# Down-projection weights read in 16 KB runs, and half of each pair's scatter moved into its last down group, in a DMA-fed mixture-of-experts block

### What does this kernel compute?

```python
def moe_ffn(h, router_w, router_b, w_gate_up, b_gate_up, w_down, b_down):
    t = h.reshape(B * S, D)                       # 256 x 1024
    top_vals, top_idx = lax.top_k((t @ router_w + router_b).astype(jnp.float32), TOP_K)
    combine = jnp.sum(jax.nn.one_hot(top_idx, N_EXPERTS) * jax.nn.softmax(top_vals)[..., None], axis=1)
    for e in range(N_EXPERTS):                    # w_gate_up[e] 1024 x 2048, w_down[e] 1024 x 1024
        gu = t @ w_gate_up[e] + b_gate_up[e]
        gate = jnp.minimum(gu[:, ::2], LIMIT); up = jnp.clip(gu[:, 1::2], -LIMIT, LIMIT)
        act = (up + 1.0) * gate * jax.nn.sigmoid(gate * ALPHA)
        out = out + combine[:, e:e + 1] * (act @ w_down[e] + b_down[e])
```

### Which lines change?

The down weights of an expert are read with four neighbouring rows to a partition (16 KB in one run) and no longer as two blocks with two rows (8 KB in one run) each; gate-up loads, whose row has 8 KB, stay as they are, two rows and 16 KB to a run. As this changes which row of the weight lies on which partition, the transposes of the activations take every fourth column: the four activation buffers are all kept (act_sb doubles), and four transposes go into one bank, twice, with one ScalarE copy each in place of four copies. All transposes of the activations now stand behind the gather's halves, those of the routing weights ahead of the last gate-up slice. And scatter_back of output columns 0 to 511 of a pair runs in the middle of its own last down group (that of Y[1]), with ScalarE's copy of Y[0] as its input; the scatter of columns 512 to 1023 stays in the next pair, behind the first gate-up slice.

```diff
-                return w[0, ...].rearrange("a (k p r) n -> p (a k) (r n)", p=P, r=2)
+                return w[0, ...].rearrange("a (p r) n -> p a (r n)", p=P)
...
-                def act_out(n):
-                    act.wait_ge(actT_mm, 4 * job + n + 1)
-                    if n == GU_BANKS - 1:
-                        act.wait_ge(onewT_mm, job + 1)
-                        nc.scalar.activation(onewT[:, :], Z[1][:, 2 * P:4 * P], ACT.Copy).then_inc(onewT_ready, 1)
-                    nc.scalar.activation(actT[:, 2 * n:2 * n + 2, :],
-                                         Z[n % 2][:, 0:2 * P].rearrange("p (b s) -> p b s", b=2),
+                def act_out(s):
+                    act.wait_ge(actT_mm, DN_SLICES * job + s + 1)
+                    nc.scalar.activation(actT[:, ROWS_DN * s:ROWS_DN * (s + 1), :],
+                                         Z[s][:, :].rearrange("p (b s) -> p b s", b=ROWS_DN),
                                          ACT.Copy).then_inc(actT_ready, 1)
+                act.wait_ge(onewT_mm, job + 1)
+                nc.scalar.activation(onewT[:, :], Y[1][:, 0:2 * P], ACT.Copy).then_inc(onewT_ready, 1)
                 sigmoid(0)
                 sigmoid(1)
+                sigmoid(2)
                 act_out(0)
-                sigmoid(2)
+                sigmoid(3)
                 act_out(1)
-                sigmoid(3)
-                act_out(2)
-                act_out(3)
...
             def scatter_back(job, d):
-                pe.wait_ge(y_ready[d], job)
+                pe.wait_ge(y_ready[d], job if d else job + 1)
                 if d == 0:
-                    pe.wait_ge(onewT_ready, job)
+                    pe.wait_ge(onewT_ready, job + 1)
+                    pe.wait_ge(actT_ready, DN_SLICES * (job + 1))
                 else:
                     pe.wait_ge(scat_read, 4 * job + TT)
...
                 for r in range(rows):
+                    if r == rows // 2 and between is not None:
+                        between()
                     for a in range(2):
...
-                    if s < N_OUT:
-                        if first:
-                            down_bias(s)
-                        else:
-                            scatter_back(job, s)
+                    if first and s < N_OUT:
+                        down_bias(s)
+                    elif s == 0:
+                        scatter_back(job, 1)
+                pe.wait_ge(onew_ready, job + 1)
+                if not first:
+                    pe.wait_ge(y_ready[1], job)
+                for t in range(TT):
+                    last = nc.tensor.transpose(Y[1][:, t * P:(t + 1) * P], onew[:, t, :], ident[:, :])
+                last.then_inc(onewT_mm, 1)
                 chunks(2 * (GU_SLICES - 1))
                 for n in range(GU_BANKS):
                     gate_up(GU_SLICES - 1, n).then_inc(slice_done, 1)
-                    if n >= 2:
-                        act_transpose(n - 2)
...
                 gather_half(0)
+                act_transposes(0)
                 gather_half(1)
-                act_transpose(2)
...
-                act_transpose(3)
+                act_transposes(1)
                 for s in range(DN_SLICES):
                     chunks(2 * (GU_SLICES + s))
...
-                        last = down(s, d)
+                        ends = s == DN_SLICES - 1
+                        last = down(s, d, (lambda: scatter_back(job, 0)) if ends and d == 1 else None)
...
-            for d in range(N_OUT):
-                scatter_back(n_jobs, d)
+            scatter_back(n_jobs, 1)
```

More of the change, by code:

```diff
@@ L170, in build @@
         y_sb = r_qb[:, 0:D]
-        act_sb = r_qb[:, D:D + CH].rearrange("p (n f) -> p n f", n=2)
+        act_sb = r_qb[:, D:2 * D].rearrange("p (s f) -> p s f", s=DN_SLICES)
         kT_b = sb("kT_b", [P, 2, SEQ])
@@ L382, in job_chunk @@
                     w, k0, rows = w_dn, (m // 2 - GU_SLICES) * ROWS_DN, ROWS_DN
-                return w[0, bass.ds(ex, 1), k0 * P:(k0 + rows) * P, :].rearrange("a (k p r) n -> p (a k) (r n)", p=P, r=2)
+                return w[0, bass.ds(ex, 1), k0 * P:(k0 + rows) * P, :].rearrange("a (p r) n -> p a (r n)", p=P)
             def load_extra(n):
@@ L427, in _ @@
                 for t in range(TT):
-                    sp.wait_ge(scat_read, 4 * n_jobs + 2 * d + t + 1)
+                    sp.wait_ge(scat_read, 4 * n_jobs + 2 * d + t + 1 if d else 4 * n_jobs + TT)
                     sp.dma_start(out[0, t * P:(t + 1) * P, d * CH:(d + 1) * CH],
@@ L1027, in _, with scatter_out @@
                                         ALU.mult).then_inc(xgT_ready, 1)
-            def scatter_out(job):
-                for d in range(N_OUT):
[L1032 to L1035, removed]
+            def scatter_out(n, d):
+                for t in range(TT):
+                    dve.wait_ge(scat_mm, n + t + 1)
+                    xs = xres[:, t, d * CH:(d + 1) * CH]
+                    nc.vector.tensor_tensor(xs, xs, Z[t][:, :], ALU.add).then_inc(scat_read, 1)
             def job_dve(job, pair):
@@ L1048, in swiglu @@
                     dve.wait_ge(sigm_ready, 4 * job + n + 1)
-                    if n >= 2:
-                        dve.wait_ge(actT_mm, 4 * job + n - 1)
-                    nc.vector.tensor_tensor(act_sb[:, n % 2, :], prod[:, n % 2, :], sigm[:, n % 2, :],
+                    nc.vector.tensor_tensor(act_sb[:, n // 2, 2 * P * (n % 2):2 * P * (n % 2 + 1)], prod[:, n % 2, :], sigm[:, n % 2, :],
                                             ALU.mult).then_inc(act_ready, 1)
-                scatter_out(job)
+                scatter_out(4 * job + TT, 1)
                 dve.wait_ge(oneh_ready, job + 1)
@@ L1071, in job_dve @@
                                             ALU.mult).then_inc(xgT_ready, 1)
+                scatter_out(4 * job + 2 * TT, 0)
+            scatter_out(0, 0)
             with dve.Fori(0, PAIRS) as i:
@@ L1080, in _ @@
                         job_dve(turn * PAIRS + i, i)
-            scatter_out(n_jobs)
+            scatter_out(4 * n_jobs + TT, 1)
         @block.tensor
@@ L1281, in scatter_back, with slice_products @@
                     mm(Z[t][:, :], onewT[:, t * P:(t + 1) * P], y_sb[:, d * CH:(d + 1) * CH]).then_inc(scat_mm, 1)
-            def slice_products(ps, lhsT, k0, rows, m, c0, first, opens, closes):
+            def slice_products(ps, lhsT, k0, rows, m, c0, first, opens, closes, between=None):
                 for r in range(rows):
+                    if r == rows // 2 and between is not None:
+                        between()
                     for a in range(2):
@@ L1299, in gate_up, with down, act_transposes @@
                                           False, s == GU_SLICES - 1)
-                def down(s, d):
+                def down(s, d, between=None):
                     return slice_products(Y[d], actT, s * ROWS_DN, ROWS_DN, 2 * (GU_SLICES + s), d * CH, first,
[L1303 to L1308, removed]
-                    else:
-                        pe.wait_ge(actT_ready, 4 * job + n - 1)
-                    for b in range(2):
-                        last = nc.tensor.transpose(Z[n % 2][:, b * P:(b + 1) * P], act_sb[:, n % 2, b::2], ident[:, :])
+                                          s == 0, s == DN_SLICES - 1, between)
+                def act_transposes(s):
+                    pe.wait_ge(act_ready, 4 * job + 2 * s + 2)
+                    pe.wait_ge(scat_read, 4 * job + TT + s + 1)
+                    for r in range(ROWS_DN):
+                        last = nc.tensor.transpose(Z[s][:, r * P:(r + 1) * P], act_sb[:, s, r::ROWS_DN], ident[:, :])
                     last.then_inc(actT_mm, 1)
@@ L1339, in job_pe @@
                 gather_half(0)
+                act_transposes(0)
                 gather_half(1)
-                act_transpose(2)
[L1342 to L1346, removed]
-                act_transpose(3)
+                act_transposes(1)
                 for s in range(DN_SLICES):
                     chunks(2 * (GU_SLICES + s))
-                    pe.wait_ge(actT_ready, 4 * job + 2 * s + 2)
+                    pe.wait_ge(actT_ready, DN_SLICES * job + s + 1)
+                    if s == 0:
+                        pe.wait_ge(onewT_ready, job + 1)
                     for d in range(DN_BANKS):
-                        last = down(s, d)
-                        if s == DN_SLICES - 1:
+                        ends = s == DN_SLICES - 1
+                        last = down(s, d, (lambda: scatter_back(job, 0)) if ends and d == 1 else None)
+                        if ends:
                             last.then_inc(slice_done, 1)
```

### What does the profiler show before the change?

The page is one execution under the profiler, slowest core; times in us unless marked ns, Lnnn a source line. Parts: engine busy times, 40 slices in busy tenths (PEclk is TensorE's granted clock), DMA queues, the critical chain, the costliest instruction groups (busy, mean ns, idle before and its releaser), DMA issues.

```text
span 1214.6 us, 13759 instructions
## 1 busy us (share of the span) xinstructions
PE 1101.3 (91%) x5185; PEld 543.9 (45%) x5185; DVE 350.3 (29%) x785; ACT 241.0 (20%) x501; POOL 73.6 (6%) x129
## 2 busy tenths in 40 slices
PE   5989899789998898989899998999998989899988
PEld 4767778673443434343434343434343434343433
DVE  4586664642130303030312121212121212121212
ACT  4476576510100001010101010101010101010101
POOL 4423430000000000000000000000000000000000
PEclk9989999789999999999999999999999999999999
DMA  8554444487899999999999999999999999999994
GB/s 278 205 192 156 164 139 157 178 336 286 336 423 428 424 430 422 431 422 431 424 427 425 428 424 429 424 428 425 427 425 426 427 426 426 425 429 424 427 424 203
DMA packets 55249, 442.14 MB, mean 364 GB/s; under 512 B 4524, under 2 KB 5624, under 8 KB 22104
## 3 DMA queue, kind: packets, MB, share of 16 engines
q1 hardware_dynamic: 52896, 436.23, 86.8%
q0 software_dynamic: 1680, 5.39, 1.7%
q10 hardware_dynamic: 648, 0.19, 0.1%
HBM read 440.69 MB, written 1.10 MB: 364 GB/s over the span
## 4 chain that ended last, share of the span: by engine, by line
DMA 50%; PE 40%; DVE 3%; ACT 3%; issue 1%; SPq 1%; POOL 1%; POOLq 0%; ACTq 0%; DVEq 0%
DMA ring<-in_expert_w_gate_up 49%; PE bank L1288 24%; PE bank L1087 14%; PE bank L1092 1%; SPq L374 1%; DMA ring<-in_w_in 1%; ACT ring_r L566 1%; ACT e L633 1%; PE bank L1312 1%; DVE gates L911 0%; DVE ring_r L781 0%; POOL ss L505 0%; DVE e L849 0%; DVE e L868 0%; POOL rs L506 0%
## 5 line engine op out<-in xcount | busy, mean ns | idle before, releaser
L1288 PE MATMUL bank<-ring,r_k 128*64 128x512 f32 x3040 | 692.5, 608 | 74.5 <-DMA ring<-in_expert_w_gate_up 72.7
L1288 PEld LDWEIGHTS bank<-ring,r_k 128*64 128x64 f32 x3040 | 238.8, 140 | 496.2 <-issue 492.4
L1035 DVE TENSOR_TENSOR xres<-xres,bank 128x512 f32<-128x512 f32 x68 | 46.8, 688 | 527.1 <-PE bank L1087 527.1
L712 ACT ACTIVATE gates<-gates 128x256 f32<-128x256 f32 x64 | 26.4, 412 | 536.7 <-DVE gates L1041 536.7
L1087 PE MATMUL bank<-ring_r,xres_r 128*128 128x512 f32 (+1 forms) x416 | 106.5, 399 | 4.6 <-ACT ring_r L566 3.6
L1087 PEld LDWEIGHTS bank<-ring_r,xres_r 128*128 128x128 f32 x416 | 76.6, 195 | 20.7 <-issue 4.0
L1041 DVE TENSOR_SCALAR gates<-bank 128x256 f32<-128x256 f32 x64 | 27.2, 424 | 185.4 <-PE bank L1288 185.2
L1087 PE MATMUL bank<-pT,yb 128*128 128x128 f32 x544 | 68.9, 287 | 1.0 <-DVE pT L994 1.0
L781 DVE TENSOR_TENSOR ring_r<-ring,ring_r 128x2048 fp32r<-128x2048 f32 (+1 forms) x30 | 66.3, 2214 | 7.8 <-ACT ring_r L566 7.8
L1087 PEld LDWEIGHTS bank<-pT,yb 128*128 128x128 f32 x544 | 67.5, 202 | 1.0 <-DVE yb L963 1.0
L1087 PE MATMUL bank<-r_qb,pT 128*128 128x512 f32 x128 | 63.5, 618 | 1.2 <-DVE xres L1035 0.8
(11 more groups left out here) (180 smaller groups left out, 587.7 us busy)
## 6 DMA issues: line engine op xcount, KB each, us to landing
ring<-in_expert_w_gate_up SPq DMA_DIRECT2D x126, 2048.0 KB, 17.1
ring<-in_expert_w_down SPq DMA_DIRECT2D x64, 2048.0 KB, 17.2
ring<-in_w_in SPq DMA_DIRECT2D x12, 2048.0 KB, 10.0
bt<-bias_line POOLq DMA_DIRECT2D x16, 256.0 KB, 4.0
ring<-in_w_out SPq DMA_DIRECT2D x2, 2048.0 KB, 9.4
xres<-in_x SPq DMA_DIRECT2D x4, 512.0 KB, 3.9
ring<-in_w_in SPq DMA_DIRECT2D x1, 1024.0 KB, 5.1
va<-in_expert_w_gate_up SPq DMA_DIRECT2D x1, 1024.0 KB, 5.3
```

The lines of the kernel that those rows point to most:

```text
L712: nc.scalar.activation(sigm[:, n % 2, :], gate_c[:, n % 2, :], ACT.Sigmoid, scale=ALPHA).then_inc(sigm_ready, 1)
L1035: nc.vector.tensor_tensor(xs, xs, Z[t][:, :], ALU.add).then_inc(scat_read, 1)
L1288: last = nc.tensor.matmul(ps[half, :], lhsT[:, k0 + r, half], chunk_row(m + a, r, c0, first), start=opens and r == 0, stop=closes and r == ...
```

### How fast was the old version?

| what | value |
|---|---|
| median of 3 runs | 1216.62 us (1216.61 to 1217.84) |
| profiled execution | 1216.42 us, its span 1214.6 us |
| TensorE busy | 1101.3 us, 91% of the span, mean granted clock 0.972 |
| VectorE, ScalarE, GpSimd busy | 350.3, 241.0, 73.6 us |
| moved by DMA | 442.14 MB in 55249 packets, mean 364 GB/s over the span |
| slices 13 to 39 of the page's 40 (30.4 us each) | 422 to 431 GB/s, DMA busy share 9 tenths or more |
| time from issue to landing of a 2048 KB load of expert weights | median 17.1 us (gate-up, 126 issues), 17.2 us (down, 64 issues) |
| chain of waits that ended last | DMA 50% (gate-up weights 49%), TensorE 40% |

### Did it help?

Change in run time: -0.45%.

The changed kernel takes 1209.86 us (median of 5 runs, 1209.48 to 1210.19) against 1216.62 us before (1215.23 to 1217.84): 6.8 us less, ratio 0.9955 with a 95% interval of 0.994 to 0.997.

What follows compares the result with a forecast made beforehand. The prediction took the weight stream's delivery to bound the expert stage, with TensorE bounding the tail. From 1216.6 us it took 4.2 us for down runs and 0.4 us for the tail: 1212.0 us, range 1209.8 to 1215.6.

Steps and rivals of the forecast that it cites:

- The loads set the pace: Expert stage, 351.37 to 1178.16 us: paced by the weight stream, TensorE idling up to 2.70 us before gate-up slices, period 59.06 us.
- TensorE work moved inside a pair is nearly free: Expert stage: moving TensorE work within a pair costs nearly nothing, since how fast the queue delivers sets the time.
- The down slice costs 0.15 us more than a gate-up slice: Load-bound stretch: 16 KB runs bring a down slice from 9.95 to 9.8 us; 28 slices times 0.15 is 4.2 us.
- The other explanation: Down stretch: gather and activation work slows it, leaving only the tail's gain, about 1216 us; chance of the same time 0.18.
- The tail gives 0.4 us: Behind the last load: one scatter (1.96 us) moves into the last down group, the second follows ScalarE's copy; gain about 0.4 us.
- the slow 7.07 us: Last gate-up slice before the change: 24 matmuls take 7.07 us, elsewhere 5.37 us, read as a lower clock for part of it.
- The regrouped transposes count as nothing: Transposes: regrouping saves those of the routing weights, but the fourth sigmoid now stands behind a copy; counted as nothing.
- The strongest way to a slower kernel: Tail: new idle time brings two more lower-clock losses and runs gain nothing, 1219.5 us; chance of slower 0.06.

### Why was the prediction nearly right, and what it sized too small?

The main cause of the 6.8 us is the length of the runs in which the down weights are read. TensorE waits for the weight loads in every pair, so the loads' rate sets the period, and each run more costs its DMA engine 9.4 ns. With only this part undone (8 KB runs, the rest as changed) the kernel took 1214.8 us, a ratio of 0.9999 (0.9984 to 1.0014) to the kernel before, and a pair took 59.04 us, as in the kernel before; with 16 KB it takes 58.74 us, with 4 KB 59.64 us. In the two profiles 4.40 us of the 6.1 us between the spans lie in the load-bound stretch, the rest, 1.80 us, in the tail behind it.

**The loads set the pace, and TensorE work moved inside a pair is nearly free: right.** With the scatter put back and the 16 KB runs kept, the period was 58.74 us as well. And two extra matmuls of 1.98 us in each pair of the kernel before, placed in a wait for a load, left its period as it was (59.03 us against 59.04).

**The down slice costs 0.15 us more than a gate-up slice because of its shorter runs, and 28 slices give 4.2 us: right by cause, and close in size.** The slice went from 9.94 to 9.79 us. The stretch became 4.40 us shorter, 3.82 us in 13 equal periods and 0.58 us in the first one. The shorter down slices explain about half of that 0.58 us; the first period also varies otherwise (58.41, 59.10 and 59.33 us in three kernels with 8 KB runs), and the cause of the rest stays open. The Trainium skill, in "DMA: Bandwidth & Descriptors", section "Why small descriptors are slow (HBM only)", gives each packet a fixed overhead of about 3 cycles; the direction agrees, and 3 cycles of the 850 MHz that the page gives would be 3.5 ns, an estimate, where the runs here show 9.4 ns, so the measurement decides. The same page of the Trainium skill, section "Where 436 GB/s comes from", puts the ceiling of the fabric at 435.2 GB/s, with which 4.19 MB would take 9.64 us, an estimate: that is the measured 9.79 us less 16 times 9.4 ns, so the trace agrees with that figure. It also says that loads from HBM are held to about 358 GB/s; the loads here ran at 428 GB/s, so there the measurement decides.

**The other explanation, that the gather and activation work slows the loads: wrong, as the prediction held more likely.** With 8 KB runs and the rest as changed, all of that work kept its new places, and the period was the old one, 59.04 us.

**The tail gives 0.4 us: this step missed; it gave 1.80 us.** The tail runs from the start of the last pair's fourth gate-up slice to the end. The prediction took its length as given apart from the scatter. Three things were in it, read at the start of the last down slice and at the start of the second scatter. Before, all matmuls of the two down slices stand in one line:

```profile
1192.36 13.96 PE L1288 MATMUL bank<-ring,r_k 128*64 128x512 f32 x64
```

With 7.09 us for the second slice, that slice starts at 1199.23, 21.07 us behind the fourth gate-up slice.

- The clock, about 1.28 us. Before, TensorE idled 2.70 us ahead of the fourth gate-up slice, and its granted clock was at the lower level, 1.2 GHz, for the start of the slice in 9 of 14 pairs, the last among them. The change takes one scatter away from behind the second gate-up slice, so an idle time of 2.7 us now stands ahead of the third slice, where the 1.7 us that a slow phase costs only eat into the next wait. The prediction read the slow 7.07 us as a risk and not as a cost that moving the idle time could take away. With the wait in the kernel before filled by two extra matmuls (0.79 us idle, 0 of 14 slices slow) the last down slice started 19.79 us behind the fourth gate-up slice and not 21.07, and the whole tail was 35.37 us and not 36.44. The difference there is only 1.07 us, as TensorE happened to stand 0.23 us longer ahead of the first scatter.
- The last load, about 0.29 us. The prediction counted 28 down slices and called what follows TensorE's. But with a TensorE at full clock the last down slice waits for its load too: it starts 19.50 us behind the fourth gate-up slice with 16 KB and started 19.79 us behind it in the filled kernel before with 8 KB. So shorter loads also pay there.
- The moved scatter, about 0.27 us where 0.4 us were forecast. From the last down slice's start to the second scatter's start it is 9.94 us now and was 10.21 us before. With the scatter put back alone it was 10.01 us, and 10.45 us in the filled kernel before: these three kernels with both scatters at the end differ by how long TensorE stands with nothing to wait for ahead of the first one (0.18, 0.40 and 0.63 us). So the gain lies between 0.07 and 0.51 us and cannot be fixed more closely from these profiles.

1.28 + 0.29 + 0.27 less 0.04 us (from the second scatter's start to the end, 5.20 us now against 5.16) is the 1.80 us.

The largest of these terms is partly luck. Had the last pair before been one of the 5 of 14 with full clock, the change would have had nothing to take away there, and that the tail now begins at full clock is likely but not certain. With the scatter in its new place TensorE waits 2.33 us ahead of the fourth slice whenever the third was not slow: in 6 of 14 pairs of the changed kernel, none of them slow, and in 13 of 28 with 8 KB and 4 KB runs, 3 of them slow. One of these was the last pair with 8 KB runs, whose fourth slice took 8.62 us, and its tail was 35.37 us and not 34.64, its longer loads included.

The granted clock shows the first of these terms (windows of TensorE's time: length, busy time with counts for PE, PEld, DVE, ACT, POOL, then the granted clock, DMA share and GB/s). Before, the idle time ahead of the last pair's fourth gate-up slice, its first 3.44 us and the next 3.63 us:

```profile
1175.46:1178.16 2.70, 0.01 (x1) 0.03 (x1) 0.00 (x0) 0.00 (x0) 0.00 (x0) 1.00 0.93 388
1178.16:1181.60 3.44, 3.44 (x10) 1.35 (x12) 0.00 (x0) 0.00 (x0) 0.00 (x0) 0.54 1.01 422
1181.60:1185.23 3.63, 3.63 (x18) 1.15 (x14) 3.15 (x8) 0.83 (x2) 0.00 (x0) 0.97 1.00 418
```

After, the start of the last pair's third gate-up slice, behind 2.71 us of idle time, and then its fourth:

```profile
1164.07:1167.50 3.43, 3.43 (x9) 1.11 (x11) 0.00 (x0) 0.00 (x0) 0.00 (x0) 0.50 0.99 420
...
1173.86:1180.95 7.09, 7.09 (x33) 2.69 (x33) 4.70 (x12) 2.31 (x4) 0.00 (x0) 1.00 0.99 421
```

The slow phase is as long as before (0.50 for 3.43 us), but it lies one slice earlier. The Trainium skill, in "TensorE: Matmul & The Clock Gate", section "HAM oscillation — how this bites in real kernels", describes a kernel whose clock falls to half behind waits for loads; the trace agrees for 9 of 14 such waits before.

**The regrouped transposes count as nothing: right in effect.** From the last pair's fourth gate-up slice to its first down slice TensorE takes 1185.78 - 1173.86 = 11.92 us, and took 12.49 us at full clock in the kernel before with its wait filled. But of the 0.57 us saved 0.50 us are spent waiting for the last load; at most the other 0.07 us are in the 0.29 us of the last load.

**The strongest way to a slower kernel, more slow phases in the tail: did not happen in the profile.** The tail there has none; with 8 KB runs and the rest as changed it had one, as many as before the change.

That the median fell by 6.8 us and the profiled span by 6.1 us stays within how far single runs lie apart (1215.23 to 1217.84 us before, 1209.48 to 1210.19 us after).

### What carries over to other kernels?

Where a saturated DMA queue sets the period, count the runs as well as the bytes: the rate of two kinds of loads in the same trace gives the cost of one run, and lengthening the shorter ones pays it back even at 8 KB, if the consumer can take the order of rows that this brings. What lies behind the last load is worth reading apart: there little is hidden (of the 1.7 us of a slow clock phase about 1.3 us came through), and idle time that TensorE must have is better placed ahead of work that has slack behind it than ahead of the tail. After each term ask what bounds next: the faster tail ran into the last load at once.

### What did the hardware show?

- A run more cost 9.4 ns of its DMA engine, with runs of 8 KB and of 4 KB alike (0.15 us for 16 more on each engine, 0.45 us for 48 more, against 16 KB), and the queue delivered 4.19 MB in 9.79 us, 428 GB/s, with 16 KB runs.
- The granted clock was at its lower level at the start of a slice behind idle time of about 2.7 us in 9 of 14 cases before and 8 of 14 after. Behind 2.33 us it was so in 8 of 14 cases with the scatter put back, and in 3 of 19 with the scatter moved, over 16, 8 and 4 KB runs. Behind about 1.78 us it was so in 4 of 14 cases in the kernel before with its wait filled by two extra matmuls, and there in none of 14 behind 0.79 us. So the length of the idle time alone does not decide it. A slow phase cost 1.7 us (8.78 us against 7.09 us for 32 matmuls).
